# First weight pieces, the first four tiles of x and the division of the top-k rounds in a fused decoder block on eight cores

## The chip, the cores and the metric

One Trainium2 chip; the same program runs on all 8 of its cores, each with its own block of 128 query rows. The time is device microseconds of the slowest core, from launch to end. All times of instructions are microseconds from the start of the core's span, and the span of one execution runs from its first to its last instruction.

## The reference

A decoder block over x of 1024 tokens by 1024 channels, float32. What matters here is its beginning and its indexer:

```python
def rms_norm(x, g):
    y = xf * lax.rsqrt(jnp.mean(xf * xf, axis=-1, keepdims=True) + EPS)
    return (y * g.astype(jnp.float32)).astype(x.dtype)
...
xn = rms_norm(h, norm_mix_g[l])
proj = jnp.einsum('bsd,dc->bsc', xn, w_in[l])      # q k v idx_q idx_k idx_w conv gates
...
dots = jnp.einsum('bqhd,bsd->bqhs', iqb.astype(jnp.float32), ikf)
score = jnp.einsum('bqhs,bqh->bqs', jax.nn.relu(dots), iwb)
score = jnp.where(causal[None], score, -jnp.inf)
top_val, top_idx = lax.top_k(score, topk)          # topk = 256
```

Attention runs over the 256 chosen keys of each query; then follow a short gated convolution, an output projection, a convolution feed-forward layer (2816 channels) and a last RMS norm.

## The kernel before

Each core needs keys and values of all 1024 tokens, and everything else for its own rows and a halo of two. x arrives transposed in eight tiles of 128 channels by 1024 tokens (512 KB each). The weights arrive in chunks of 8 blocks of 128 by 128 (512 KB).

**Products in three parts.** For the index key, the keys and the values, TensorE multiplies in a rounded format, so each operand is split into a high part (a rounded copy) and a low part (the rest), and a product is three matmuls (L554, L555, L556: high by high, low by high, high by low). ScalarE makes the high parts (of x times gain in L970, of early weights in L951, of other weights in L944), VectorE the low parts (of x in L1468, of early weights in L1443, of others in L433, some of them on GpSimd).

**The first stage.** SyncE's queue loads, in this order: blocks 0 to 3 of the index-key chunk, tile 0 of x in two halves of 512 tokens, blocks 0 to 3 of the first key chunk, tiles 1 and 2 of x in halves, blocks 4 to 7 of the two chunks, tiles 3 to 7 whole, then the index weights, four index-query chunks, constants. ScalarE and VectorE walk the tiles in the same order. Behind the high part of tile 2 come the high parts of the second weight halves; from tile 3 on ScalarE also squares the tile three back (L965), and from tile 4 on VectorE adds such a square to the running sum (L1462). The last three squares and sums follow the loop, on VectorE behind the product that makes `xo` (L1478). TensorE takes tile by tile: for tile k the index-key product, then that of the first key chunk, 12 matmuls of 512 columns. Then comes the first index-query chunk (L564, 16 matmuls), then `token_squares` (L616), which waits for all seven sums of `square_sum`, then the rest of the index queries, index weights and small transposes, all in one fixed order. Part of the same order on VectorE: behind the sums, the low part of the index key (L1485).

**The selection.** VectorE builds the scores (L1535) and then finds the 256 largest per query by 32 rounds; one round is a max of 8 (L1548) and a replacement of these 8 (L1549). Other VectorE work is put between the rounds by hand. Behind round 16 stands the masked maximum of the halo's logits (`hl`, L1600 and L1593); behind round 18 the reciprocal of the halo's sums (L1604), which waits for ScalarE's exponential of the same logits (L1128); behind round 19 the low part of the halo's probabilities (L1607). ScalarE scales the halo's probabilities by the reciprocal (`hp`, L1124) and TensorE transposes them (`hpt`, L786) when its convolution output chunks (L564 with `cv`) are done. Behind them TensorE goes on to the value products (64 groups of three matmuls), whose results ScalarE (L1148, L1149) and GpSimd (L1394) split.

The tensor engine's order is written out by hand in `schedule()`; `four_pairs` puts `token_squares` behind the first index-query chunk:

```python
            pe.wait_ge(xo_done, 1)
            four_pairs("iq", C_IQ, [token_squares, index_weights, small_transposes])
...
                take("ssq")
                pe.wait_ge(square_sum, SUMS)
```

Of the kernel before, what the change touches and what calls it, by code (L numbers as in the profile page):

```python
# [25 lines left out]
DT = D // P  # L26
# [27 lines left out]
C_IK = 0  # L54
C_IQ = 2
C_KEY = [1, 6, 7, 8]
# [24 lines left out]

DOWN_PARTS = {"dn_a": slice(0, HALF), "dn_b": slice(HALF, HALF + 256), "dn_c": slice(HALF + 256, D)}
LAST_DOWN = 4
HALVED_X = 3
EARLY_TILES = DOWN_PARTS["dn_c"].start // P
EARLY_DOWN = 6

# [4 lines left out]

EARLY_HALVES = [(C_IK, 0), (C_KEY[0], 0), (C_IK, 1), (C_KEY[0], 1)]
WHOLE = [c for c in SPLIT if c not in (C_IK, C_KEY[0])]
HALF_BLOCKS = [slice(0, 4), slice(4, 8)]


def lo_engine(c):  # L100
# [95 lines left out]
def build(nc, xT, gain_dram, iw_dram, wts, consts, cbias_dram, hbias_dram, gfin_dram, out_dram, hs_dram, rr_dram):  # L196
# [4 lines left out]
    SLOT, BEFORE, LAP = slots()  # L201
# [129 lines left out]
    with ctx:  # L331
        pair = [ctx.enter_context(nc.psum_tensor(f"pair{i}", [P, 2 * HALF], f32)) for i in range(4)]

        def sem(name):
            return ctx.enter_context(nc.semaphore(name))
# [2 lines left out]
        gfin_in, res_in = sem("gfin_in"), sem("res_in")  # L338
        iw_in = sem("iw_in")
        x_loaded = {(d, n): sem(f"x_loaded{d}_{n}") for d in range(DT) for n in range(2 if d < HALVED_X else 1)}  # L340
        early_loaded = {x: sem(f"early_loaded{x[0]}_{x[1]}") for x in EARLY_HALVES}
        w_loaded = {a: sem(f"w_loaded{a}") for a in sorted(set(SLOT.values()))}
        w_hi_done = sem("w_hi_done")
        early_hi, early_lo = sem("early_hi"), sem("early_lo")
# [60 lines left out]

        def wait_early_low(eng, c, half):

            eng.wait_ge(early_lo, EARLY_HALVES.index((c, half)) + 1)

        def wait_loaded(eng, c):  # L410

# [61 lines left out]
        @block.sync  # L473
        def _(sp):
            def load_chunk(c):
                s = SLOT[c]
                if BEFORE[c] is not None:

                    wait_output(sp, BEFORE[c])
                sp.dma_start(w_raw[s][:].rearrange("p a b -> p (a b)"), wts[c]).then_inc(w_loaded[s], 16)  # L480

            def load_half(c, n):
                s, b = SLOT[c], HALF_BLOCKS[n]
                sp.dma_start(w_raw[s][:, b].rearrange("p a b -> p (a b)"),
                             wts[c][:, b.start * P:b.stop * P]).then_inc(early_loaded[c, n], 16)

            def load_x(d):
                for n, cols in enumerate(input_loads(d)):
                    sp.dma_start(x_in[:, d, cols], xT[d][:, cols]).then_inc(x_loaded[d, n], 16)  # L489

            load_half(C_IK, 0)
            load_x(0)
            load_half(C_KEY[0], 0)
            load_x(1)
            load_x(2)
            load_half(C_IK, 1)
            load_half(C_KEY[0], 1)
            for d in range(3, DT):
                load_x(d)
            sp.dma_start(iw_raw[:].rearrange("p a b -> p (a b)"), iw_dram).then_inc(iw_in, 16)  # L500
            for p in range(HT):
                load_chunk(C_IQ + p)
            sp.dma_start(const[:], consts).then_inc(const_in, 16)
            sp.dma_start(cbias[:], cbias_dram).then_inc(cbias_in, 16)
            sp.dma_start(hbias[0:2], hbias_dram).then_inc(hbias_in, 16)
            for c in range(C_KEY[1], C_Q + 1):
                load_chunk(c)

            wait_evacuated(sp, "iwt")
            sp.dma_start(rr_dram, rr_row[0:ST]).then_inc(rr_stored, 16)  # L510
            sp.wait_ge(rr_stored, 16)
            sp.dma_start(rrms_bc[:], rr_dram.rearrange("t p -> (t p)").partition_broadcast(P)).then_inc(rrms_in, 16)
            for c in range(C_Q + 1, C_UP):
                load_chunk(c)

            wait_output(sp, ("o", HT - 1))
            for d in range(DT):
                sp.dma_start(x_res[:, d], xT[d][:, OWN + 2:S]).then_inc(res_in, 16)
            early = 0
            for c in range(C_UP, C_DN):  # L520
                load_chunk(c)
                if c == C_UP + DT:
                    sp.dma_start(gfin[:], gfin_dram).then_inc(gfin_in, 16)
                if early < EARLY_DOWN and c == C_UP + 20 + 4 * early:
                    load_chunk(C_DN + early)
                    early += 1
            for c in range(C_DN + EARLY_DOWN, N_CHUNKS):
                load_chunk(c)
            for n, cols in enumerate(HALVES):
                if n:  # L530
                    sp.wait_ge(result_done, 2)
                else:
                    sp.wait_ge(first_done, 1)
                sp.dma_start(out_dram[:, cols], result[:, cols]).then_inc(out_stored[n], 16)
            for n in range(2):
                sp.wait_ge(out_stored[n], 16)

        @block.tensor
        def _(pe):
# [60 lines left out]
            for n in range(5):  # L600
                T.matmul(psum("ssq")[:, 0:2 * NQ], warm[:, 0:P], warm[:], start=True, stop=True)

            for k in range(DT):
                if k % 4 == 0:
                    wait_early_low(pe, C_IK, k // 4)
                first_products("ik", C_IK, k, sum(len(input_steps(d)) for d in range(k)) + 1)
                if k % 4 == 0:
                    wait_early_low(pe, C_KEY[0], k // 4)
                first_products(("k", 0), C_KEY[0], k)

            def token_squares():
# [323 lines left out]
        def _(act):  # L935
# [8 lines left out]
                    A.copy(w_hi[SLOT[n]][:], w_raw[SLOT[n]][:]).then_inc(w_hi_done, 1)  # L944
                    split[0] += 1

            def hi_half(c, n):

                act.wait_ge(early_loaded[c, n], 16)
                b = HALF_BLOCKS[n]  # L950
                A.copy(w_hi[SLOT[c]][:, b], w_raw[SLOT[c]][:, b]).then_inc(early_hi, 1)  # L951

            def sqrt(dst, src):
# [3 lines left out]
            act.dma_start(gain[:], gain_dram).then_inc(gain_in, 16)  # L957
            act.wait_ge(ones_set, 2)
            A.activation(small[:, 40:41], ones[:, 0:1], ACT.Sqrt).then_inc(table_ready, 1)
            hi_half(C_IK, 0)  # L960
            act.wait_ge(gain_in, 16)

            def square(d):

                A.activation(sq[:, d], x_in[:, d], ACT.Square).then_inc(square_done, 1)  # L965

            for d in range(DT):
                for cols in input_steps(d):
                    wait_x(act, d, cols)
                    A.activation(xg_hi[:, d, cols], x_in[:, d, cols], ACT.Copy,  # L970
                                 scale=gain[:, d:d + 1]).then_inc(gained_hi, 1)
                if d == 0:
                    hi_half(C_KEY[0], 0)
                if d == 2:
                    hi_half(C_IK, 1)
                    hi_half(C_KEY[0], 1)
                if d >= 3:
                    square(d - 3)
            act.wait_ge(iw_in, 16)
            A.copy(iw_st[:, :, 0:ROW], iw_raw[:]).then_inc(iw_hi_done, 1)  # L980
            for d in range(DT - 3, DT):
                square(d)

            wait_output(act, "ik")
# [434 lines left out]
        def _(dve):  # L1419
# [17 lines left out]
                        low_part(dve, WHOLE[low[0]])  # L1437
                    low[0] += 1

            def lo_half(c, n):  # L1440
                dve.wait_ge(early_hi, EARLY_HALVES.index((c, n)) + 1)
                s, b = SLOT[c], HALF_BLOCKS[n]
                V.tensor_tensor(w_lo[s][:, b], w_raw[s][:, b], w_hi[s][:, b].bitcast(f32),  # L1443
                                ALU.subtract).then_inc(early_lo, 1)

# [6 lines left out]
                step(newton, V.tensor_scalar(t, t, -0.5, 1.5, ALU.mult, ALU.add))  # L1452


            lo_half(C_IK, 0)
            dve.wait_ge(gain_in, 16)
            gained = 0

            def add_square(d):

                dve.wait_ge(square_done, d + 1)
                step(square_sum, V.tensor_tensor(sq[:, 0], sq[:, 0], sq[:, d], ALU.add))  # L1462

            for d in range(DT):
                for cols in input_steps(d):
                    gained += 1
                    dve.wait_ge(gained_hi, gained)
                    V.scalar_tensor_tensor(xg_lo[:, d, cols], x_in[:, d, cols], gain[:, d:d + 1],  # L1468
                                           xg_hi[:, d, cols].bitcast(f32),
                                           ALU.mult, ALU.subtract).then_inc(gained_lo, 1)  # L1470
                if d == 0:
                    lo_half(C_KEY[0], 0)
                if d == 2:
                    lo_half(C_IK, 1)
                    lo_half(C_KEY[0], 1)
                if d >= 4:
                    add_square(d - 3)
            V.tensor_tensor(xo[:], x_in[:, :, OWN:S], gain[:].unsqueeze(2).to_broadcast([P, DT, NT]),  # L1478
                            ALU.mult).then_inc(xo_done, 1)
            for d in range(DT - 3, DT):  # L1480
                add_square(d)

            dve.wait_ge(ik_hi_done, 1)
# [101 lines left out]
            for a, rows in enumerate((slice(0, HD), slice(HD, P))):  # L1585
                V.tensor_copy(diagonal[rows, a::2, LOW_ROW:LOW_ROW + HQ:NH],
                              q_lo[rows, :, 0:2]).then_inc(q_blocks_done, 1)
            topk_rounds(13, 17)

            def masked_max(name, dst, src, mask, m):  # L1590

# [7 lines left out]

            step(hmask_done, V.tensor_tensor(hmask[0:HQ], hmask[0:HQ], psum("hl")[LOW_ROW:LOW_ROW + HQ], ALU.add))  # L1600
            masked_max("hl", hp[0:HQ], psum("hl")[0:HQ], hmask[0:HQ], negmax[0:HQ, NH:NH + 1])
            topk_rounds(17, 19)
            dve.wait_ge(hexp_done, 1)
            step(hrecip_done, V.reciprocal(recips[0:HQ, NH:NH + 1], sums[0:HQ, NH:NH + 1]))  # L1604
            topk_rounds(19, 20)
            dve.wait_ge(hpt_hi_done, 1)
            V.tensor_tensor(hpt_lo[:].rearrange("p t q h -> p (t q h)"), psum("hpt")[:, 0:P],  # L1607
                            hpt_hi[:].rearrange("p t q h -> p (t q h)").bitcast(f32),
# [232 lines left out]
```

## Time and profile before

| | |
|---|---|
| median of 3 runs | 360.26 us (359.85 to 360.34) |
| the profiled execution | 359.8 us, of which the slowest core's span is 357.9 |
| spans of the 8 cores | 356.6 to 357.9 us |
| mean granted TensorE clock | 0.996 to 0.999 of full speed |
| TensorE busy (matmuls) | 347.0 us, 97% of the span |
| VectorE busy | 281.0 us, 79% |
| ScalarE busy | 157.6 us, 44% |
| GpSimd busy | 106.1 us, 30% |
| HBM read | 74.29 MB |

The profile is of one execution, its page that of the slowest core (core 4). Matmuls are pipelined: one of 512 columns is shown with 0.39 us and the next one starts 0.23 us after it. L12 is line 12 of the kernel before.

### The profile page before, as it was taken

Reading aid. Unit: us, or ns where it says so; the run is one execution under the profiler, and the core shown is the slowest. Engines: PE = TensorE matmul, PEld = TensorE weight load, DVE = VectorE, ACT = ScalarE, POOL = GpSimd, SP = SyncE. Lnnn points to the kernel's source line nnn. Section 1 sums busy time; section 2 is a strip of 40 time slices with the busy share of each in tenths; the row PEclk is TensorE's granted clock in tenths of the full one; section 3 lists DMA queues with packets and bytes.
Section 4 is the critical chain, followed back from the end, with each engine's and each line's share of the span. In section 5 each row is a group of like instructions: output and inputs, shape, how many; then the busy total and the mean of one; then the engine's idle time right before and its main releaser. Section 6 shows DMA issues by size and latency. Waiting matters only on the chain.

```text
span 357.9 us, 6309 instructions; the slowest of 8 cores (356.6 to 357.9 us)
## 1 busy us (share of the span) xinstructions
PE 347.0 (97%) x2498; PEld 321.6 (90%) x2498; DVE 281.0 (79%) x519; ACT 157.6 (44%) x242; POOL 106.1 (30%) x89
## 2 busy tenths in 40 slices
PE   8899999999999999999999999999999999999993
PEld 7688867789999998999988999999999999999983
DVE  2699689999999998999848884315777887886964
ACT  4796564532573227200488871133101122316932
POOL 0000102699799907700480000023002222220000
PEclk9999999999999999999999999999999999999999
DMA  7995430376999944033369425899999999679921
GB/s 157 349 328 180 144 118 3 117 224 196 293 298 335 324 191 171 2 117 117 119 197 297 136 80 161 241 341 327 309 312 326 347 333 329 212 211 274 318 80 60
DMA packets 23845, 77.61 MB, mean 217 GB/s; under 512 B 2812, under 2 KB 4612, under 8 KB 23688
## 3 DMA queue, kind: packets, MB, share of 16 engines
q1 hardware_dynamic: 22340, 73.78, 65.1%
q10 hardware_dynamic: 1476, 3.43, 3.3%
q8 instruction: 20, 0.33, 0.5%
q14 instruction: 9, 0.07, 0.1%
HBM read 74.29 MB, written 0.54 MB: 209 GB/s over the span
## 4 chain that ended last, share of the span: by engine, by line
PE 59%; DVE 28%; ACT 4%; DMA 3%; issue 2%; POOL 2%; SPq 1%; DVEq 0%; ACTq 0%; POOLq 0%
PE pair L564 32%; PE pair L554 7%; PE pair L555 7%; PE pair L556 7%; DVE score L1549 7%; DVE top L1548 7%; DMA x_in<-xT_dram 3%; DVE score L1535 3%; DVE rank_out L1564 2%; DVE tie_out L1568 2%; DVE rank_out L1566 2%; PE pair L831 2%; POOL v_st L1394 2%; PE pair L818 1%; SPq L489 1%
## 5 line engine op out<-in xcount | busy, mean ns | idle before, releaser
L564 PE MATMUL pair<-hg,w_raw 128*128 128x130 f32 x704 | 79.1, 274 | 0.0
L564 PEld LDWEIGHTS pair<-hg,w_raw 128*128 128x128 f32 x704 | 78.9, 190 | 0.0
L564 PE MATMUL pair<-xo,w_raw 128*128 128x130 f32 (+1 forms) x576 | 67.2, 276 | 0.5 <-ACT v_st L1149 0.5
L564 PEld LDWEIGHTS pair<-xo,w_raw 128*128 128x128 f32 x576 | 65.8, 191 | 1.3 <-ACT v_st L1149 1.0
L433 POOL TENSOR_TENSOR w_lo<-w_raw,w_hi 128x1024 fp32r<-128x1024 f32 x10 | 23.6, 2366 | 66.3 <-ACT w_hi L944 66.3
L1548 DVE MAX8 top<-score 128x8 f32<-128x1024 f32 x32 | 39.3, 1227 | 1.0
L1549 DVE MATCH_REPLACE8 score<-top,score 128x1024 f32<-128x1024 f32 x32 | 38.7, 1209 | 0.0
L554 PE MATMUL pair<-xg,w_hi 128*128 128x512 f32 (+1 forms) x81 | 32.4, 400 | 2.1 <-DVE w_lo L1443 1.2
L555 PE MATMUL pair<-xg,w_hi 128*128 128x512 f32 (+1 forms) x81 | 31.4, 387 | 0.0
L556 PE MATMUL pair<-xg,w_lo 128*128 128x512 f32 (+1 forms) x81 | 31.4, 387 | 0.0
L944 ACT CAST w_hi<-w_raw 128x1024 fp32r<-128x1024 f32 x29 | 29.5, 1047 | 2.8 <-DMA w_raw<-wts_dram 2.8
L1224 ACT ACTIVATE sg<-y 128x256 f32<-128x256 f32 x11 | 4.6, 417 | 57.6 <-DVE y L1715 57.6
L1708 DVE TENSOR_SCALAR y<-upm,const 128x128 f32<-128x128 f32 x44 | 23.5, 576 | 0.8
L433 DVE TENSOR_TENSOR w_lo<-w_raw,w_hi 128x1024 fp32r<-128x1024 f32 x19 | 22.1, 1218 | 2.5 <-ACT w_hi L944 2.4
L554 PE MATMUL pair<-w_hi,xg 128*128 128x448 f32 x64 | 23.5, 367 | 0.0
L555 PE MATMUL pair<-w_lo,xg 128*128 128x448 f32 x64 | 23.4, 365 | 0.0
L556 PE MATMUL pair<-w_hi,xg 128*128 128x448 f32 x64 | 23.4, 365 | 0.0
L554 PEld LDWEIGHTS pair<-xg,w_hi 128*128 128x128 f32 x81 | 15.2, 188 | 8.2 <-DVE xg L1468 1.9
L554 PE MATMUL pair<-w_hi,u_hi 128*128 128x256 f32 (+1 forms) x66 | 21.2, 321 | 0.1
L555 PE MATMUL pair<-w_lo,u_hi 128*128 128x256 f32 (+1 forms) x66 | 21.1, 320 | 0.0
L556 PE MATMUL pair<-w_hi,u_lo 128*128 128x256 f32 (+1 forms) x66 | 21.0, 317 | 0.0
L1148 ACT ACTIVATE v_f<-pair,rr 128x448 f32<-128x448 f32 x8 | 5.1, 635 | 30.0 <-PE pair L556 27.7
(252 smaller groups left out, 644.2 us busy)
## 6 DMA issues: line engine op xcount, KB each, us to landing
w_raw<-wts_dram SPq DMA_DIRECT2D x125, 512.0 KB, 8.0
x_in<-xT_dram SPq DMA_DIRECT2D x5, 512.0 KB, 10.7
k_st<-k_lo ACTq DMA_DIRECT2D x8, 256.0 KB, 5.8
x_in<-xT_dram SPq DMA_DIRECT2D x6, 256.0 KB, 7.9
w_raw<-wts_dram SPq DMA_DIRECT2D x4, 256.0 KB, 7.4
s_bc<-hs_dram ACTq DMA_DIRECT2D x1, 1024.0 KB, 4.2
x_res<-xT_dram SPq DMA_DIRECT2D x8, 65.0 KB, 3.3
cbias<-cbias_dram SPq DMA_DIRECT2D x1, 512.0 KB, 17.1
```

The lines of the kernel that those rows point to most:

```text
L433: who.tensor_tensor(w_lo[s][:], w_raw[s][:], w_hi[s][:].bitcast(f32), ALU.subtract).then_inc(w_lo_done[lo_engine(c)], 1)
L554: T.matmul(out, a_hi, b_hi, start=first, stop=False)
L555: T.matmul(out, a_hi, b_lo, start=False, stop=False)
L556: return T.matmul(out, a_lo, b_hi, start=False, stop=last)
L564: last = T.matmul(out, w_raw[s][:, first_block + k], x[:, k, cols], start=k == 0, stop=k == blocks - 1)
L831: last = T.matmul(psum(name)[:, a * HALF:a * HALF + 2 * NQ], v_st[:, t, 2 * p + a].rearrange("p x d -> p (x d)"), pt[:, p % 2, t, a].rearr ...
L944: A.copy(w_hi[SLOT[n]][:], w_raw[SLOT[n]][:]).then_inc(w_hi_done, 1)
L1394: G.tensor_tensor(v_st[:, t, 0:VH, 1], by_head(v_f[t % 2][:]), v_st[:, t, 0:VH, 0].bitcast(f32), ALU.subtract).then_inc(v_lo_done, 1)
L1535: V.scalar_tensor_tensor(score[:], rel[:, hh % 2], iw_tok[:, hh:hh + 1], cbias[:] if hh == 0 else score[:], ALU.mult, ALU.add))
L1548: step(topk_step, V.max(top8[:], score[:]))
L1549: step(topk_step, V.match_replace(score[:], top8[:], score[:], TAKEN))
L1708: V.tensor_scalar(dst[:, m], src[:, m, 2:NQ], tap(m, 2), None, ALU.mult).then_inc(tap2_done, 1)
```

## The change

The first two weight chunks are loaded, and split, in three pieces of 2, 2 and 4 blocks instead of two halves of 4 blocks. The new load order is: piece 0 of the index-key chunk, tile 0, piece 0 of the first key chunk, tile 1, pieces 1 of both, tiles 2 and 3, pieces 2 of both, tiles 4 to 7. Tile 3 is now loaded and split in halves too. ScalarE and VectorE take pieces 1 behind tile 1 and pieces 2 behind tile 3. Squares start one tile later: at tile 4 on ScalarE, and sums at tile 5 on VectorE, so that four of each, not three, follow the loop. TensorE waits for weight pieces at tiles 0, 2 and 4. In the selection, one round moves from before the halo's masked maximum (rounds 13 to 15 instead of 13 to 16 stand ahead of it), and the reciprocal now stands behind round 17, the low part of the halo's probabilities behind round 19 as before. The number of rounds stays 32.

```diff
-HALVED_X = 3
+HALVED_X = 4
...
-EARLY_HALVES = [(C_IK, 0), (C_KEY[0], 0), (C_IK, 1), (C_KEY[0], 1)]
+EARLY_PIECES = [(c, n) for n in range(3) for c in (C_IK, C_KEY[0])]
...
-HALF_BLOCKS = [slice(0, 4), slice(4, 8)]
+PIECE_BLOCKS = [slice(0, 2), slice(2, 4), slice(4, 8)]
...
-            load_half(C_IK, 0)
+            load_piece(C_IK, 0)
             load_x(0)
-            load_half(C_KEY[0], 0)
+            load_piece(C_KEY[0], 0)
             load_x(1)
+            load_piece(C_IK, 1)
+            load_piece(C_KEY[0], 1)
             load_x(2)
-            load_half(C_IK, 1)
-            load_half(C_KEY[0], 1)
-            for d in range(3, DT):
+            load_x(3)
+            load_piece(C_IK, 2)
+            load_piece(C_KEY[0], 2)
+            for d in range(4, DT):
                 load_x(d)
...
+            first_blocks = [b.start for b in PIECE_BLOCKS]
             for k in range(DT):
-                if k % 4 == 0:
-                    wait_early_low(pe, C_IK, k // 4)
+                if k in first_blocks:
+                    wait_early_low(pe, C_IK, first_blocks.index(k))
...
                 if d == 0:
-                    hi_half(C_KEY[0], 0)
-                if d == 2:
-                    hi_half(C_IK, 1)
-                    hi_half(C_KEY[0], 1)
-                if d >= 3:
-                    square(d - 3)
+                    hi_piece(C_KEY[0], 0)
+                if d in (1, 3):
+                    hi_piece(C_IK, (d + 1) // 2)
+                    hi_piece(C_KEY[0], (d + 1) // 2)
+                if d >= 4:
+                    square(d - 4)
...
-            for d in range(DT - 3, DT):
+            for d in range(DT - 4, DT):
                 square(d)
...
                 if d == 0:
-                    lo_half(C_KEY[0], 0)
-                if d == 2:
-                    lo_half(C_IK, 1)
-                    lo_half(C_KEY[0], 1)
-                if d >= 4:
-                    add_square(d - 3)
+                    lo_piece(C_KEY[0], 0)
+                if d in (1, 3):
+                    lo_piece(C_IK, (d + 1) // 2)
+                    lo_piece(C_KEY[0], (d + 1) // 2)
+                if d >= 5:
+                    add_square(d - 4)
...
-            for d in range(DT - 3, DT):
+            for d in range(DT - 4, DT):
                 add_square(d)
...
-            topk_rounds(13, 17)
+            topk_rounds(13, 16)
...
-            topk_rounds(17, 19)
+            topk_rounds(16, 18)
             dve.wait_ge(hexp_done, 1)
             step(hrecip_done, V.reciprocal(recips[0:HQ, NH:NH + 1], sums[0:HQ, NH:NH + 1]))
-            topk_rounds(19, 20)
+            topk_rounds(18, 20)
```

## Rows read from the trace of the kernel before

**Rows 1.** The page of core 4, busy time; below it spans of cores 0, 4, 7.

```profile
PE 347.0 (97%) x2498; PEld 321.6 (90%) x2498; DVE 281.0 (79%) x519; ACT 157.6 (44%) x242; POOL 106.1 (30%) x89
...
core 0: 357.8 us, clock 0.996
...
core 4: 357.9 us, clock 0.999
...
core 7: 357.3 us, clock 0.997
```

**Rows 2.** Timeline of TensorE, core 4: start, duration, idle before, its releaser.

```profile
18.20 0.50 PE L554 MATMUL pair<-xg,w_hi 128*128 128x512 f32 x1 [0.46 <-DVE xg L1468]
...
31.95 1.95 PE L564 MATMUL pair<-xo,w_raw 128*128 128x130 f32 x16
33.73 1.85 PE L616 MATMUL pair<-ones,sq 128*128 128x1 f32 x16
```

**Rows 3.** Timeline of ScalarE, then VectorE, core 4, from tile 3 on.

```profile
15.67 1.15 ACT L970 ACTIVATE xg<-x_in,gain 128x1024 fp32r<-128x1024 f32 x1 [1.23 <-DMA x_in<-xT_dram]
...
17.67 1.13 ACT L970 ACTIVATE xg<-x_in,gain 128x1024 fp32r<-128x1024 f32 x1
...
16.86 1.28 DVE L1468 SCALAR_TENSOR_TENSOR xg<-x_in,gain,xg 128x1024 fp32r<-128x1024 f32 x1 [1.64 <-ACT xg L970]
18.84 1.28 DVE L1468 SCALAR_TENSOR_TENSOR xg<-x_in,gain,xg 128x1024 fp32r<-128x1024 f32 x1 [0.70 <-ACT xg L970]
20.04 1.22 DVE L1462 TENSOR_TENSOR sq<-sq 128x1024 f32<-128x1024 f32 x1
...
29.84 3.74 DVE L1462 TENSOR_TENSOR sq<-sq 128x1024 f32<-128x1024 f32 x3
```

**Rows 4.** Load of tile 4 by itself, core 4, then core 0: issue, landing.

```profile
L489 SPq DMA_DIRECT2D x_in<-xT_dram x1: 711/711/711, 7.0 to 7.0; - x1
DMA to landing us min/median/max: 10.1/10.1/10.1
...
L489 SPq DMA_DIRECT2D x_in<-xT_dram x1: 432/432/432, 6.8 to 6.8; - x1
DMA to landing us min/median/max: 10.9/10.9/10.9
```

**Rows 5.** Timeline of ScalarE, core 0: tile 3.

```profile
15.95 1.15 ACT L970 ACTIVATE xg<-x_in,gain 128x1024 fp32r<-128x1024 f32 x1 [1.50 <-DMA x_in<-xT_dram]
```

**Rows 6.** Loads of tile 7 and of the index weights (128 KB), core 4.

```profile
L489 SPq DMA_DIRECT2D x_in<-xT_dram x1: 738/738/738, 9.1 to 9.1; - x1
DMA to landing us min/median/max: 13.6/13.6/13.6
...
L500 SPq DMA_DIRECT2D iw_raw<-iw_dram x1: 446/446/446, 9.9 to 9.9; - x1
DMA to landing us min/median/max: 13.1/13.1/13.1
```

**Rows 7.** Timeline of VectorE, ScalarE and TensorE, core 4, around the halo's probabilities.

```profile
131.81 1.21 DVE L1600 TENSOR_TENSOR hmask<-hmask,pair 16x1024 f32<-16x1024 f32 x1
...
139.54 1.15 ACT L1124 ACTIVATE hp<-hp,recips 16x1024 f32<-16x1024 f32 x1 [0.69 <-DVE recips L1604]
...
129.16 3.73 PE L564 MATMUL pair<-xo,w_raw 128*128 128x130 f32 x32
132.73 7.33 PE L564 MATMUL pair<-cv,w_raw 128*128 128x130 f32 x64
140.84 0.64 PE L786 MATMUL pair<-const,hp 16*128 16x16 f32 x8 [0.78 <-ACT hp L1124]
```

**Rows 8.** The same place of TensorE in core 7.

```profile
133.42 7.33 PE L564 MATMUL pair<-cv,w_raw 128*128 128x130 f32 x64
140.74 0.64 PE L786 MATMUL pair<-const,hp 16*128 16x16 f32 x8
```

**Rows 9.** Timeline of VectorE, core 4: the first masked maximum behind the selection.

```profile
181.66 1.23 DVE L1593 CUSTOM_DVE_ANT_0 probs<-pair,score 128x1024 f32<-128x1024 f32 x1 [4.24 <-PE pair L809]
```

More of the change, by code:

```diff
@@ L340, in build @@
         x_loaded = {(d, n): sem(f"x_loaded{d}_{n}") for d in range(DT) for n in range(2 if d < HALVED_X else 1)}
-        early_loaded = {x: sem(f"early_loaded{x[0]}_{x[1]}") for x in EARLY_HALVES}
+        early_loaded = {x: sem(f"early_loaded{x[0]}_{x[1]}") for x in EARLY_PIECES}
         w_loaded = {a: sem(f"w_loaded{a}") for a in sorted(set(SLOT.values()))}
@@ L406, in wait_early_low @@
         def wait_early_low(eng, c, half):
-            eng.wait_ge(early_lo, EARLY_HALVES.index((c, half)) + 1)
+            eng.wait_ge(early_lo, EARLY_PIECES.index((c, half)) + 1)
         def wait_loaded(eng, c):
@@ L480, in load_chunk, with load_piece @@
                 sp.dma_start(w_raw[s][:].rearrange("p a b -> p (a b)"), wts[c]).then_inc(w_loaded[s], 16)
-            def load_half(c, n):
-                s, b = SLOT[c], HALF_BLOCKS[n]
+            def load_piece(c, n):
+                s, b = SLOT[c], PIECE_BLOCKS[n]
                 sp.dma_start(w_raw[s][:, b].rearrange("p a b -> p (a b)"),
@@ L601, in _ @@
                 T.matmul(psum("ssq")[:, 0:2 * NQ], warm[:, 0:P], warm[:], start=True, stop=True)
+            first_blocks = [b.start for b in PIECE_BLOCKS]
             for k in range(DT):
-                if k % 4 == 0:
-                    wait_early_low(pe, C_IK, k // 4)
+                if k in first_blocks:
+                    wait_early_low(pe, C_IK, first_blocks.index(k))
                 first_products("ik", C_IK, k, sum(len(input_steps(d)) for d in range(k)) + 1)
-                if k % 4 == 0:
-                    wait_early_low(pe, C_KEY[0], k // 4)
+                if k in first_blocks:
+                    wait_early_low(pe, C_KEY[0], first_blocks.index(k))
                 first_products(("k", 0), C_KEY[0], k)
@@ L945, in hi_upto, with hi_piece @@
                     split[0] += 1
-            def hi_half(c, n):
+            def hi_piece(c, n):
                 act.wait_ge(early_loaded[c, n], 16)
-                b = HALF_BLOCKS[n]
+                b = PIECE_BLOCKS[n]
                 A.copy(w_hi[SLOT[c]][:, b], w_raw[SLOT[c]][:, b]).then_inc(early_hi, 1)
@@ L959, in _ @@
             A.activation(small[:, 40:41], ones[:, 0:1], ACT.Sqrt).then_inc(table_ready, 1)
-            hi_half(C_IK, 0)
+            hi_piece(C_IK, 0)
             act.wait_ge(gain_in, 16)
@@ L1438, in lo_upto, with lo_piece @@
                     low[0] += 1
-            def lo_half(c, n):
-                dve.wait_ge(early_hi, EARLY_HALVES.index((c, n)) + 1)
-                s, b = SLOT[c], HALF_BLOCKS[n]
+            def lo_piece(c, n):
+                dve.wait_ge(early_hi, EARLY_PIECES.index((c, n)) + 1)
+                s, b = SLOT[c], PIECE_BLOCKS[n]
                 V.tensor_tensor(w_lo[s][:, b], w_raw[s][:, b], w_hi[s][:, b].bitcast(f32),
```

2 lines of the change are left out of this document (1 added, 1 removed).

## The prediction

> **What bounds the kernel now.** I read the page first. TensorE is busy 97% of the span [rows 1], so a change can shorten the time only where TensorE waits, or by moving a wait. The list of waits and TensorE's own timeline then give the few places where it does. In the first stage it stands several times for an input; the stall that decides is the last, before tile 3, whose first matmul starts at 18.20 after 0.46 idle [rows 2]. From there to 31.95 it works without a gap, five tiles at 2.75 us each, and everything earlier is forgotten. Around the halo's probabilities it stands 0.78 us for ScalarE's scaling [rows 7]. Those two places are what the two halves of the change aim at. Third, I followed what else the end of the first stage waits for: the squares. VectorE ends its last sum at 29.84 + 3.74 = 33.58 [rows 3], and TensorE starts `token_squares`, which needs it, at 33.73 [rows 2]. The slack there is 0.15 us, of which a handoff takes about 0.06 (VectorE's part of tile 3 ends at 18.14, the matmul starts at 18.20). TensorE and the squares are both tied to the landing of tile 3, and arrive together.
>
> **The first stage, TensorE's side.** Tile 3 is now ahead of 256 KB of weight pieces that used to precede it, and in halves, so its first half needs neither the last 256 KB of the tile nor ScalarE and VectorE for a whole tile. TensorE's wait at tile 3 goes. Counting its stall as idle 0.46 plus 0.16 for a drained pipeline (the last 512-column matmul is shown with 0.39, the pitch is 0.23), that alone would bring TensorE to its first index-query chunk 0.62 us earlier. The next input that is late is tile 4, still whole. Its bytes stand behind the same 3.1 MB as before, so it lands as before: in core 4 at 7.0 + 10.1 = 17.1 [rows 4]. Add ScalarE 1.15, VectorE 1.3 and the handoff: TensorE can start it at 19.6, before 18.20 + 2.75 = 20.95. So TensorE could be done with the first products at 19.6 + 4 x 2.75 = 30.6 instead of 31.95. If only that counted, the stage would be 1.3 us shorter.
>
> **The first stage, VectorE's side.** It doesn't only that count. The squares now start one tile later. Before, with A3 the time at which ScalarE starts tile 3 (15.67), the sums end at A3 + 17.9. Now, with A4 for tile 4: VectorE starts its part of tile 4 at A4 + 1.17; no sum follows it; tile 5 can't start on VectorE before 1.98 later, as ScalarE puts a square between two tiles (16.86 to 18.84 [rows 3]); from there on the work is what followed 18.84 before, gapless, 14.74 us, less one tile step (18.84 to 20.04, 1.20). The sums end at A4 + 1.17 + 1.98 + 13.54 = A4 + 16.7. So compared with before they end (A4 - A3) - 1.2 later, and TensorE starts `token_squares` (A4 - A3) - 1.3 later once the slack of 0.09 is used. A4 is the landing of tile 4: ScalarE has been idle by then. In core 4 this gives 17.1 - 15.67 - 1.3 = +0.15; in core 0, 6.8 + 10.9 = 17.7 against 15.95, so +0.45 [rows 4, 5]. TensorE, ready for it between 32.4 and 33.1, stands 0.8 to 1.5 us at L616. The 1.3 us are turned into a new wait, and a little more is lost: 0.3 us, between -0.1 (tile 4 1.2 us behind tile 3) and +0.7 (2.0 us; ScalarE started tile 4 2.00 after tile 3 without waiting, so it had landed by then [rows 3]).
>
> **The added loads.** Two more weight pieces, one more half of x, and four pieces with rows of 1 KB. The three more issues (about 0.45 us each on SP's queue) lie under the 10 us from issue to landing [rows 4]; without that cover they would cost 1.4. Small rows: the index weights, 128 KB with rows of 1 KB, land at 23.0, tile 7, ahead of them in the queue, at 22.7 [rows 6]. 0.3 us for 128 KB is what its bytes take, so I price the small rows at 0; were each of the four to cost its 0.3 again, tile 4 would land 1.2 later. The Trainium skill speaks against such pieces ("DMA: Bandwidth & Descriptors", Bandwidth: it wants transfers batched to 1 MiB or more). By its fit of 2 us and bytes over 436e3 for each transfer, a piece by itself would take 2.3 us by that estimate, and two more of them, not overlapped, would put tile 4 over 4 us later; the trace doesn't agree, with 0.3 us between the landings of neighbours in a full queue.
>
> **The rounds.** One round, two instructions, is 2.6 us and moves from ahead of the masked maximum to behind it. In core 4 the maximum's first step then could start at 131.81 - 2.6 = 129.2; `hl` is done when TensorE goes on, at 129.16 plus its pipeline [rows 7], so it starts there at 129.3. The reciprocal comes early enough that ScalarE's scaling no longer waits 0.69 for it, and starts at 138.85, right behind its weight copy. TensorE's transposes then start 7.32 behind the first convolution output chunk, as in core 7, which had no such wait (133.42 to 140.74 [rows 8]): 140.05 instead of 140.84, a gain of 0.79. In core 0 the wait was 0.52, in core 7 none. A second effect is possible: from the start of that chunk to the end of the span core 4 takes 357.9 - 132.73 = 225.2, core 7 357.3 - 133.42 = 223.9 [rows 1, 7, 8], so up to 1.3 can hang on the wait. I take 1.0 for core 4, 0.5 for core 0, 0 for core 7. VectorE itself is not shorter, and needn't be: behind the selection it stands 4.24 us for TensorE [rows 9], which covers the 0.8 that TensorE gains; if that cover were gone, nothing would be gained here.
>
> **The sum.** Core 4: 357.9 + 0.15 - 1.0 = 357.05. Core 0: 357.8 + 0.45 - 0.5 = 357.75. Core 7: 357.3 + 0.3 (the middle) = 357.6. The slowest counts, and before four cores stood at 357.8 or above. I take 357.5, 0.4 less than 357.9. The profiled execution took 359.8, 1.9 more than its span and 0.5 less than the median of the runs, 360.26. I take the difference off the median: 359.9.
>
> **The rivals.**
>
> *Most of it comes through.* The squares' bound is light: tile 4 lands 1.2 behind tile 3, the first stage costs nothing, and the slowest core is one that had the halo's wait. The gain is then 0.8 to 1.3: 359.2. For it: core 4's -1.0 and only +0.15. Against it: cores like 7, without the wait, were only 0.6 below the slowest, and now set the end. Chance 0.27.
>
> *The first stage gains its 1.3 us.* This would need the squares to end early, which nothing in the sum above allows unless tile 4 lands over a microsecond earlier, though its bytes ahead are the same. With the rounds: 360.26 - 1.3 - 0.8 = 358.2. Chance 0.06.
>
> *Slower, by the squares.* Tile 4 lands late in some core, by small pieces or by loads that crowd each other. From A4 - A3 = 1.3 on, each microsecond goes straight into TensorE's wait at L616; slower than before by 0.2% (0.7 us) needs A4 - A3 = 2.5 in a core without the halo's wait, where even core 0 showed 1.75. With the 1.2 us for small rows it would be 0.3 + 1.2 - 0.4 = +1.1: 361.4. Chance 0.13.
>
> *The rounds do nothing.* ScalarE's exponential or its weight copy is then late instead, or a core without the wait is the slowest. The first stage's +0.3 alone stands: 360.5. Inside the forecast's class; chance 0.14.
>
> **How the numbers follow.** 0.2% is 0.72 us, about what a measurement of this kernel can tell from no change. The forecast, a gain of 0 to 0.7, has 0.40. Same: 0.40 + 0.14, 0.54 in all. Faster: 0.27 + 0.06, 0.33. Slower: 0.13. The likeliest case alone ranges from 359.5 to 360.3. The range of 8 in 10 takes in the first rival down to 358.9 and part of the slower one up to 360.9.
>
> **What would show it.** In the profile after: TensorE has no wait before tile 3, and the second index-key piece is never waited for; tile 4 is waited for at most shortly; a new wait of about 0.8 to 1.5 us stands before `token_squares`, released by VectorE's sum of squares, which ends at about 33.9 in a typical core; the wait for `hp` is gone in all cores; `hmask` starts right behind `hl`. I am wrong if `token_squares` starts well before 33.7, if tile 4 lands over 2 us behind the old landing of tile 3, or if the wait for `hp` stays.

## The result, and the profile after

The changed kernel takes 363.3 us (median of 6 runs, 362.06 to 364.39) against 360.3 for the kernel before on the same chip. The ratio is 1.0086, 95% interval 1.0057 to 1.0114: about 3.1 us slower. The forecast was 359.9, with 0.13 for slower, and its range ended at 360.9. Executions in which one die ran at a lower granted clock and more than 1% longer are left out of all ratios here and below.

The changed kernel's line numbers are 3 or 4 higher: L616 is now L620, L564 L567, L1462 L1466, L1468 L1472, L489 is the same. The spans of all cores come first, with the mean granted clock; [rows 1] had 357.8, 357.9 and 357.3 for cores 0, 4, 7.

```profile
core 0: 358.3 us, clock 0.993
core 1: 358.9 us, clock 0.993
core 2: 358.8 us, clock 0.993
core 3: 358.4 us, clock 0.997
core 4: 358.9 us, clock 0.993
core 5: 360.2 us, clock 0.994
core 6: 358.3 us, clock 0.998
core 7: 362.3 us, clock 0.990
```

This execution took 364.39, the longest of the six. One core sets its time, core 7, and its clock is the lowest; in the other five executions the slowest were cores 7, 3, 1, 1 and 6. TensorE's timeline, first in core 4 (start, duration, idle before it and its releaser), answers to [rows 2]:

```profile
20.15 0.47 PE L557 MATMUL pair<-xg,w_hi 128*128 128x512 f32 x1 [0.92 <-DVE xg L1472]
...
31.16 1.95 PE L567 MATMUL pair<-xo,w_raw 128*128 128x130 f32 x16
34.30 1.95 PE L620 MATMUL pair<-ones,sq 128*128 128x1 f32 x16 [1.20 <-DVE sq L1466]
```

The wait before tile 3 is gone. A wait of 0.92 us before tile 4 has come, and one of 1.20 before `token_squares`. The same in core 7, with what follows:

```profile
22.00 0.47 PE L557 MATMUL pair<-xg,w_hi 128*128 128x512 f32 x1 [1.98 <-DVE xg L1472]
...
33.01 1.95 PE L567 MATMUL pair<-xo,w_raw 128*128 128x130 f32 x16
36.15 2.35 PE L620 MATMUL pair<-ones,sq 128*128 128x1 f32 x16 [1.20 <-DVE sq L1466]
38.36 3.81 PE L567 MATMUL pair<-xo,w_raw 128*128 128x130 f32 x16
41.82 2.08 PE L661 MATMUL pair<-xg,iw_st 128*48 128x260 f32 x8
43.70 2.27 PE L567 MATMUL pair<-xo,w_raw 128*128 128x130 f32 x16
```

Read the first two L567 lines with x16. Ahead of the wait, 16 matmuls of 130 columns take 1.95; behind it as many take 3.81. From `token_squares` on nothing stands idle. The busy table by stretches says why (columns: the stretch, its length, busy time and instructions of TensorE, its weight loads, VectorE, ScalarE, GpSimd; then the granted clock, the DMA share and GB/s). Core 7, then core 3, which waited 1.23 at the same place:

```profile
34.00:36.00 2.00, 0.95 (x9) 0.76 (x7) 1.97 (x2) 0.21 (x1) 0.00 (x0) 1.00 1.02 356
36.00:38.00 2.00, 1.85 (x15) 1.85 (x15) 1.93 (x3) 1.75 (x2) 0.66 (x2) 0.88 0.28 113
38.00:40.00 2.00, 2.00 (x10) 2.00 (x10) 0.79 (x3) 1.22 (x2) 0.00 (x0) 0.50 0.00 0
40.00:42.00 2.00, 2.00 (x12) 1.99 (x11) 0.85 (x5) 0.00 (x0) 0.00 (x0) 0.50 0.00 0
42.00:44.00 2.00, 2.00 (x11) 1.88 (x10) 0.00 (x0) 1.32 (x2) 0.00 (x0) 0.50 0.29 94
44.00:46.00 2.00, 2.00 (x17) 1.79 (x16) 1.92 (x5) 0.00 (x0) 0.00 (x0) 0.91 0.45 168
```

```profile
36.00:38.00 2.00, 2.00 (x19) 2.00 (x19) 1.69 (x3) 0.81 (x2) 0.00 (x0) 1.00 0.09 35
38.00:40.00 2.00, 2.00 (x20) 1.99 (x19) 0.88 (x5) 1.82 (x4) 0.00 (x0) 1.00 0.06 14
```

In core 7 the granted clock is 0.50, the lower of the two levels (1.2 GHz), for 6.8 us: 10 to 12 matmuls in 2 us instead of 20. Summed over the stretch, one minus the clock is 3.41 us. Cores 1, 2, 4 and 5 lose 1.71 us each in the same way; cores 3 and 6 lose nothing; core 0 had its half clock earlier, at 8 to 12 us, for 1.7. In the profiled execution of the kernel before no core was below 1.00 there.

ScalarE and VectorE of core 4, answering to [rows 3]:

```profile
17.54 1.15 ACT L974 ACTIVATE xg<-x_in,gain 128x1024 fp32r<-128x1024 f32 x1 [1.93 <-DMA x_in<-xT_dram]
```

```profile
18.72 1.28 DVE L1472 SCALAR_TENSOR_TENSOR xg<-x_in,gain,xg 128x1024 fp32r<-128x1024 f32 x1 [2.08 <-ACT xg L974]
20.71 1.28 DVE L1472 SCALAR_TENSOR_TENSOR xg<-x_in,gain,xg 128x1024 fp32r<-128x1024 f32 x1 [0.70 <-ACT xg L974]
...
29.25 5.00 DVE L1466 TENSOR_TENSOR sq<-sq 128x1024 f32<-128x1024 f32 x4
```

The sums end at 34.25, 16.7 behind ScalarE's start of tile 4 at 17.54, and they do so in all eight cores. That start is late: forecast was 17.1. The load of tile 4 by itself, core 4 and then core 7, answers to [rows 4]:

```profile
L489 SPq DMA_DIRECT2D x_in<-xT_dram x1: 679/679/679, 8.2 to 8.2; - x1
...
DMA to landing us min/median/max: 9.3/9.3/9.3
```

```profile
L489 SPq DMA_DIRECT2D x_in<-xT_dram x1: 580/580/580, 8.2 to 8.2; - x1
...
DMA to landing us min/median/max: 11.2/11.2/11.2
```

It is issued 1.2 later than before (7.0) and lands at 17.5 and 19.4. Last, the halo's probabilities in core 4, against [rows 7]: the first convolution output chunk, and 7.32 behind its start, without a wait, the transposes.

```profile
135.24 7.33 PE L567 MATMUL pair<-cv,w_raw 128*128 128x130 f32 x64
142.56 0.64 PE L790 MATMUL pair<-const,hp 16*128 16x16 f32 x8
```

### The profile page after: what moved, and what is told of

It reads as the page before. It is cut to its first block, busy times and chain, and to the rows that moved or that the text cites. A ratio compares the mean times of both kernels' runs of the same rounds, so it can differ in the third digit from the quotient of the medians.

```text
span 362.3 us, 6319 instructions; the slowest of 8 cores (358.3 to 362.3 us)
## 1 busy us (share of the span) xinstructions
PE 350.7 (97%) x2498; PEld 325.4 (90%) x2498; DVE 281.8 (78%) x522; ACT 158.0 (44%) x245; POOL 106.0 (29%) x89
## 4 chain that ended last, share of the span: by engine, by line
PE 79%; DVE 7%; ACT 4%; DMA 3%; issue 2%; SPq 2%; POOL 2%; DVEq 0%; ACTq 0%; POOLq 0%
PE pair L567 46%; PE pair L557 9%; PE pair L559 8%; PE pair L558 8%; DMA x_in<-xT_dram 3%; DVE sq L1466 2%; PE pair L835 2%; POOL v_st L1398 2%; SPq L489 1%; DVE score L1539 1%; DVE xg L1472 1%; PE pair L782 1%; PE pair L822 1%; SPq L484 1%; ACT v_f L1152 1%
## 5 line engine op out<-in xcount | busy, mean ns | idle before, releaser
L567 PE MATMUL pair<-hg,w_raw 128*128 128x130 f32 x704 | 79.1, 274 | 0.0
L567 PEld LDWEIGHTS pair<-hg,w_raw 128*128 128x128 f32 x704 | 78.9, 190 | 0.0
L567 PE MATMUL pair<-xo,w_raw 128*128 128x130 f32 (+1 forms) x576 | 69.1, 281 | 0.2 <-ACT v_st L1153 0.2
L567 PEld LDWEIGHTS pair<-xo,w_raw 128*128 128x128 f32 x576 | 68.0, 196 | 0.9 <-ACT v_st L1153 0.4
L557 PE MATMUL pair<-xg,w_hi 128*128 128x512 f32 (+1 forms) x81 | 32.3, 399 | 2.7 <-DVE xg L1472 2.6
L558 PE MATMUL pair<-w_lo,u_hi 128*128 128x256 f32 (+1 forms) x66 | 20.9, 317 | 0.0
L559 PEld LDWEIGHTS pair<-xg,w_lo 128*128 128x128 f32 x81 | 15.2, 188 | 3.2
```

The costliest lines, as they stand in the source:

```text
L557: T.matmul(out, a_hi, b_hi, start=first, stop=False)
L558: T.matmul(out, a_hi, b_lo, start=False, stop=False)
L559: return T.matmul(out, a_lo, b_hi, start=False, stop=last)
L567: last = T.matmul(out, w_raw[s][:, first_block + k], x[:, k, cols], start=k == 0, stop=k == blocks - 1)
```

## The experiments

One theory stood at the start, **A**: the new wait before `token_squares`, and the fall of the granted clock behind it, are the loss. Its rivals: the new loads cost it in some other way, or the rounds do. All times are medians; ratios are to the kernel before on the same chip, with their 95% interval. "Half clock" means a core whose granted clock falls to 0.50 between 34 and 46 us; "tile 4" is the end of its load, median of eight cores. The last three columns are read from one profiled execution of each kernel.

| kernel | ratio | stands before `token_squares`, us | half clock | tile 4, us |
|---|---|---|---|---|
| before | | under 0.2 | 0 of 8 | 17.3 |
| changed | 1.0086 (1.0057 to 1.0114) | 1.12 to 1.24 | 5 of 8 | 18.1 |
| rounds alone | 1.0008 (0.9985 to 1.0031) | under 0.2 | 0 | 17.3 |
| loads alone | 1.0085 (1.0063 to 1.0107) | 1.19 to 1.23 | 8 | 17.9 |
| changed, 7 filling matmuls | 1.0059 (1.0037 to 1.0082) | 0.35 to 0.69 | 5 | 18.3 |
| changed, 12 filling matmuls | 1.0018 (0.9996 to 1.0040) | none | 0 | 18.1 |
| changed, squares put back | 1.0028 (1.0013 to 1.0042) | 0.40 to 0.44 | 4 | 18.1 |
| the same, tile 3 whole | 1.0016 (1.0002 to 1.0030) | 0.41 to 0.45 | 6 | 18.1 |
| before, squares one tile later | 1.0048 (1.0024 to 1.0071) | up to 0.36 | 4 | 17.1 |
| changed, `token_squares` later | 1.0010 (0.9994 to 1.0026) | none | 0 | 18.3 |
| before, rounds, `token_squares` later | 0.9991 (0.9969 to 1.0013) | none | 0 | 17.8 |
| halves of four blocks, tile 3 ahead | 1.0017 (0.9999 to 1.0035) | up to 0.44 | 5 | 17.5 |
| the same, `token_squares` later | 0.9959 (0.9941 to 0.9978) | none | 0 | 17.6 |
| before, rounds, second halves split | 0.9995 (0.9964 to 1.0027) | under 0.2 | 0 | 17.4 |

**The rounds alone.** The kernel before with

```diff
-            topk_rounds(13, 17)
+            topk_rounds(13, 16)
...
-            topk_rounds(17, 19)
+            topk_rounds(16, 18)
...
-            topk_rounds(19, 20)
+            topk_rounds(18, 20)
```

> The kernel before with the new division of the top-k rounds alone. Theory A (the loss comes from the first stage: a wait before token_squares and a fall of TensorE's clock behind it; the rounds are innocent): the wait of about 0.8 us for the halo's scaling is gone, no core shows a clock below full level from 30 to 45 us, and the time is 0.3 to 0.9 us below before, a ratio of 0.9975 to 0.9995. Rival R (the new division itself costs, as the masked maximum now waits for hl and the rounds behind it shift): a ratio above 1.002.

Measured 361.16 against 360.81. No core waits for `hp`, and from `token_squares` to the end every core takes 322.8 to 323.4, where cores with the wait had taken 323.8 to 324.2. The slowest core hardly profits: 357.6 against 357.9. Over all executions in the ratio, the cores' mean span falls from 357.7 to 357.3, and the slowest core's, 359.2 against 358.9, doesn't. The interval of the ratio still leaves room for a gain of 0.5 us.

**The loads alone.** The changed kernel with the three lines of rounds put back.

> The changed kernel with the old division of the rounds: the loads, pieces and later squares alone. Theory A: all of the loss is here. Every core waits 1.1 to 1.3 us before token_squares, some of the eight cores show TensorE at half clock for 3 us or more behind it, and the time is 3 to 4.5 us above before, a ratio of 1.008 to 1.012 (the changed kernel's 1.0086 plus what the rounds gave). Rival R: less than half of the loss, a ratio below 1.004.

363.89: the whole loss is here. All eight cores stand about 1.2 us and then all eight have the half clock, cores 0 and 6 for 6.8 us. The wait of 0.5 to 0.8 us for `hp` is back in seven cores, and the ratio, 1.0085, can't be told from the 1.0086 with it gone. The cores' mean span over all executions can: 360.2, and 359.3 with it gone.

**Seven filling matmuls.** TensorE gets work while it would stand; its result is not used.

```diff
                 take("ssq")
+                for n in range(7):
+                    T.matmul(psum("ssq")[:, 0:2 * NQ], warm[:, 0:P], warm[:], start=True, stop=True)
                 pe.wait_ge(square_sum, SUMS)
```

> The changed kernel with 7 matmuls of 260 columns on constant data put ahead of the wait of token_squares, into the bank that token_squares then overwrites: about 1.1 us of work in the 1.2 us in which TensorE stood idle. The squares are as late as in the changed kernel. Theory A (half of the loss is the clock that falls behind the idle time): the half clock behind 36 us is gone or rare, and the time falls by 1.5 to 3 us against the changed kernel, a ratio to before of 1.001 to 1.004. Rival L (the whole loss is the lateness of the squares and of tile 4; the clock falls anyway, or costs nothing): no change, a ratio of 1.007 to 1.010.

362.72, a smaller return than expected. They fill only 0.5 to 0.8 of the 1.2 us, and the clock falls all the same in five cores. So the experiment had not removed what it meant to remove.

**Twelve filling matmuls.** The same with 12 instead of 7.

> The changed kernel with 12 matmuls of 260 columns (their result is not used) ahead of the wait before token_squares, where 7 had left 0.35 to 0.69 us of standing. token_squares is not to start earlier, 0 to 0.3 us later. Theory A (standing and the clock that falls behind it are two costs, the second only where TensorE has stood): no wait of over 0.2, no half clock between 36 and 45 us in any core, but the 1.2 us by which the sums are late stay: 361.8 to 362.8 us, ratio 1.002 to 1.005 to the kernel before. Rival W (the fall comes from the 16 one-column matmuls, wait or not): half clock in as many cores as with 7 matmuls (5 of 8), ratio 1.005 to 1.008.

361.3, ratio 1.0018: just below what Theory A gave. Core 3, the timeline and then two stretches:

```profile
32.12 1.95 PE L568 MATMUL pair<-xo,w_raw 128*128 128x130 f32 x16
33.83 1.67 PE L620 MATMUL pair<-warm 128*128 128x260 f32 x12
35.34 1.84 PE L623 MATMUL pair<-ones,sq 128*128 128x1 f32 x16
37.04 2.03 PE L568 MATMUL pair<-xo,w_raw 128*128 128x130 f32 x16
```

```profile
32.00:36.00 4.00, 4.00 (x37) 3.96 (x35) 3.90 (x4) 2.79 (x3) 0.66 (x2) 1.00 0.81 251
36.00:40.00 4.00, 4.00 (x37) 3.99 (x37) 2.39 (x8) 2.32 (x5) 0.00 (x0) 1.00 0.01 3
```

`token_squares` starts as late as in the changed kernel (34.6 to 35.9 over the cores, against 34.2 to 36.2), so the useful work is no earlier. Only the standing is gone, and with it every half clock behind it: the chunk behind `token_squares` takes 2.03, and 0.0086 - 0.0018 = 0.0068, about 2.4 us, comes back. This is the clearest split of the loss: most of it, some 2.4 of 3.1 us, goes with the clock and not with the late sums. The size is loose, as the two intervals together leave 1.2 to 3.7. That the clock is what came back can be read from every execution: one minus the mean granted clock, times the span, is 2.5 us per core in the changed kernel, 1.2 with 12 fillers, and 1.1 to 1.2 in the kernel before. The 16 one-column matmuls, which a rival blamed, are still there.

**The squares put back** to follow tile 3, in the changed kernel.

```diff
-                if d >= 4:
-                    square(d - 4)
+                if d >= 3:
+                    square(d - 3)
...
-                if d >= 5:
-                    add_square(d - 4)
+                if d >= 4:
+                    add_square(d - 3)
```

> The changed kernel with the old order of the squares: ScalarE squares from tile 3 on and VectorE adds from tile 4 on, three of each behind the loop. Loads and pieces are the changed ones. Theory A: VectorE's first sum fills the idle time between tiles 4 and 5, the sums end about 1.2 us earlier relative to tile 4, TensorE's wait before token_squares shrinks to 0.3 us or less, the half clock goes, and the time is at or below before, a ratio of 0.995 to 1.002. Rival L2 (late landings of tile 4, up to 19.4 us, are the loss, whatever the squares do): a ratio above 1.004.

361.65: two thirds of the loss go. The expectation took the wait to vanish; 0.4 is left, since tile 4 is late, and it is enough. Cores 3 and 7 of this one execution are alike up to there:

```profile
34.03 1.95 PE L620 MATMUL pair<-ones,sq 128*128 128x1 f32 x16 [0.41 <-DVE sq L1466]
35.84 3.07 PE L567 MATMUL pair<-xo,w_raw 128*128 128x130 f32 x16
38.56 1.88 PE L661 MATMUL pair<-xg,iw_st 128*48 128x260 f32 x8
```

```profile
34.11 1.95 PE L620 MATMUL pair<-ones,sq 128*128 128x1 f32 x16 [0.44 <-DVE sq L1466]
35.91 2.03 PE L567 MATMUL pair<-xo,w_raw 128*128 128x130 f32 x16
37.70 1.21 PE L661 MATMUL pair<-xg,iw_st 128*48 128x260 f32 x8
```

Core 3 falls to the half clock, core 7 doesn't. From `token_squares` to the end the four cores that fall take 324.73 on the mean, the four others 323.13: 1.6 us, what the clock lost (1.71).

**The squares one tile later, in the kernel before.** The reverse edit, with loads and rounds untouched.

> The kernel before, loads and rounds untouched; only the squares and their sums start one tile of x later, as in the changed kernel. Theory A (a wait before token_squares, and the fall of the granted clock behind it, cost the time): tile 4 is there at 17.1 to 17.7, the sums end 16.7 later, at 33.8 to 34.4, so a wait of 0.2 to 0.7 us comes before token_squares, and behind it the granted clock goes to 0.50 in some cores, for 3.4 us. 360.8 to 362.4 us, ratio 1.001 to 1.006. Rival L (the new order of the loads itself makes the run longer, not the wait): no half clock, ratio 0.999 to 1.001.

362.5, ratio 1.0048. The loads aren't needed for the loss. `token_squares` starts at 33.05 to 34.69, before at 33.16 to 34.41: hardly later. Yet four cores have the half clock behind it. In core 4 the standing is so short that the profile prints none, 2.07 from the chunk's start to `token_squares` where [rows 2] had 1.78:

```profile
31.75 1.95 PE L564 MATMUL pair<-xo,w_raw 128*128 128x130 f32 x16
33.82 1.95 PE L616 MATMUL pair<-ones,sq 128*128 128x1 f32 x16
35.63 3.45 PE L564 MATMUL pair<-xo,w_raw 128*128 128x130 f32 x16
```

**`token_squares` behind the second index-query chunk,** in TensorE's program and in the planner's order; loads and squares as changed.

```diff
-    o = ["ik", ("k", 0), ("w", C_IQ), "ssq", ("w", C_IQ + 1), "iw", ...
+    o = ["ik", ("k", 0), ("w", C_IQ), ("w", C_IQ + 1), "ssq", "iw", ...
...
-            four_pairs("iq", C_IQ, [token_squares, index_weights, small_transposes])
+            four_pairs("iq", C_IQ, [lambda: None, squares_and_weights, small_transposes])
```

> The changed kernel with token_squares moved behind the second index-query chunk, on TensorE's order and in the planner; everything else as it is, the loads too. Theory A: the sums still end at tile 4 plus 16.7, 34.5 to 36, but TensorE has other work then: no wait of 1.2 us, no half clock between 36 and 45 us in any core, and 1.2 plus 1.7 us of the slowest cores come back: 359.8 to 361.2 us, ratio 0.998 to 1.002 to the kernel before. Rival L: the loads cost it in another way, ratio 1.005 to 1.009 as for the changed kernel, with the half clock still there or a new wait for the weights. Rival P (16 one-column matmuls bring the clock down wherever they stand): half clock behind them in some cores all the same, ratio 1.003 to 1.006.

361.16, ratio 1.0010: wait and fall are gone together. Core 3 of it:

```profile
32.46 3.73 PE L567 MATMUL pair<-xo,w_raw 128*128 128x130 f32 x32
36.03 1.84 PE L620 MATMUL pair<-ones,sq 128*128 128x1 f32 x16
```

**The same order in the kernel before with the new rounds.**

> The kernel before with the new division of the top-k rounds and with token_squares behind the second index-query chunk. There was no wait before token_squares and no half clock in the kernel before, so Theory A expects nothing: ratio 0.997 to 1.002, like the rounds alone (1.0008). Rival P: half clock behind the one-column matmuls in their new place in some cores, ratio 1.003 to 1.006. Rival O (the squares' place costs something of its own, the inverse square roots come too late for the index queries): a new wait for them, ratio above 1.004.

360.92, as expected: where there was no wait, moving `token_squares` gives nothing that can be measured.

**Halves of four blocks.** The kernel before with only the fourth tile halved and moved ahead, and the new rounds; no pieces of two. ScalarE and VectorE take the second halves behind tile 3, as the loads now come (not shown in the cut, like the rounds).

```diff
-HALVED_X = 3
+HALVED_X = 4
...
+            load_x(3)
             load_half(C_IK, 1)
             load_half(C_KEY[0], 1)
-            for d in range(3, DT):
+            for d in range(4, DT):
```

> The kernel before with the fourth tile of x in halves and ahead of the second halves of the two early chunks, the halves left whole (four blocks, 256 KB), squares as before, new rounds. Against the changed kernel with the squares put back (361.65 us, ratio 1.0028, tile 4 started by ScalarE at 18.1 to 18.9, wait before token_squares 0.40 to 0.44) it leaves out only the pieces of two blocks. Theory S (the two more issues and the rows of 1 KB make tile 4 late): tile 4 starts 0.7 to 1.0 earlier, at 17.2 to 18.0; ratio 0.998 to 1.001. Rival C (the half of tile 3 and chance make it late): tile 4 at 18.1 to 18.9 again, ratio 1.002 to 1.004.

Tile 4 lands at 17.5, not 18.1, though one core has it at 19.0; the half clock is in five cores. 361.38, between what the two theories gave.

**The same with `token_squares` later.**

> The kernel before with the fourth tile of x in halves and ahead of the second halves of the early chunks (left whole), the squares' place as before, the new rounds, and token_squares behind the second index-query chunk. If the two costs found (wait with clock fall, and tile 4 late by the pieces of two) are all there is, both are out here: tile 4 started at 17.1 to 18.6, no wait before token_squares, no half clock at 36 to 45: ratio 0.996 to 1.000. Rival (tile 4 is late enough even so that TensorE stands before it for what it gained at tile 3): ratio 0.999 to 1.003.

359.95 against 361.08, ratio 0.9959: faster than the kernel before, and the only kernel here whose interval lies below 1. TensorE, core 4:

```profile
31.02 3.73 PE L565 MATMUL pair<-xo,w_raw 128*128 128x130 f32 x32
34.59 1.84 PE L617 MATMUL pair<-ones,sq 128*128 128x1 f32 x16
36.30 1.14 PE L658 MATMUL pair<-xg,iw_st 128*48 128x260 f32 x8
```

It starts the index queries at 31.02, where [rows 2] had 31.95: in this core the gain of the first stage is there, and nothing takes it back. Five cores have spans of 355.6 to 356.1; cores 0, 1 and 3, with a half clock between 8 and 16 us, 358.2, 358.3 and 356.7. In these three the index queries start at 32.3 to 33.8, so that the mean of the eight starts, 32.0, is that of the kernel before: in this execution these three cores lost what the other five gained.

**The second halves split in the old place.** Two issues of two blocks for each second half, behind tile 2.

```diff
+                for b in [HALF_BLOCKS[0]] if n == 0 else [slice(4, 6), slice(6, 8)]:
+                    sp.dma_start(w_raw[s][:, b]..., wts[c][:, b.start * P:b.stop * P])...
```

> The kernel before with the new rounds, and the second half of each early chunk (four blocks) loaded by two issues of two blocks, in the same place: the two more issues and 512 KB in rows of 1 KB, but behind tile 2 instead of ahead of it. Tile 3 and tile 4 landed at 15.7 and 17.3 on the mean of the cores of the kernel before, tile 4 at 18.2 in the changed kernel. Theory E (small pieces cost the queue only where it is just filling, ahead of tiles 0 to 2): tile 3 lands within 0.2 of before, ratio 0.999 to 1.002. Theory I (each piece of two blocks costs the queue 0.1 to 0.2 wherever it stands): tile 3 and tile 4 land 0.4 to 0.6 later, TensorE waits as much longer at tile 3, ratio 1.001 to 1.003.

Tile 4 at 17.4, one core at 21.5; ratio 0.9995. Four issues in rows of 1 KB cost nothing there, apart from that core, which single executions of other kernels show too (20.9 with the loads of before). Tile 4 is issued at 8.5 there (median of the cores), as late as the 8.4 of the changed kernel and later than the 6.9 of the kernel before: the later issue isn't what makes it land late.

**Tile 3 whole, in its new place,** in the changed kernel with the squares put back (`HALVED_X = 3`).

> The changed kernel with the squares put back and tile 3 loaded whole, in one issue instead of two, in its new place ahead of the last pieces. Against the changed kernel with the squares put back (ratio 1.0028, tile 4 started at 18.1 to 18.9) it leaves out the one more half. Theory H (the half of tile 3 is 0.3 to 0.5 of what makes tile 4 late): tile 4 at 17.6 to 18.5, on the mean 0.3 to 0.5 earlier; the wait before token_squares smaller by as much only where the squares follow tile 4. Rival: tile 4 as late as with the half, 18.0 to 18.9 (the pieces of two alone do it). Ratio 1.000 to 1.004 in both.

Tile 4 lands at 18.1 with it halved or whole, and the wait is 0.41 to 0.45 as before (ratio 1.0016): the half costs nothing that shows, and Theory H is not borne out.

## Why the prediction was wrong

**The step that failed: the wait at L616 was priced as a wait.** The forecast had TensorE "stands 0.8 to 1.5 us at L616", and it stands 1.12 to 1.24. But it counted that as idle time alone, traded against the wait removed, and took the same matmuls behind it to cost the same. They ran at the half clock in five cores of eight, which cost 1.71 us in four of them and 3.41 in core 7. Filled with idle work, the same late sums cost 0.0018; left standing, 0.0086. Over the runs here, the half clock behind `token_squares` came in 13 of 16 cores that stood 1.1 to 1.3 us (the changed kernel and the loads alone), in 5 of 8 that stood 0.35 to 0.69 behind the fillers, and in 19 of 28 in which `token_squares` started 2.04 to 2.39 behind the start of its chunk. It came in none of the 28 where that was 1.78 to 2.00, and in none of the 32 of the four kernels with no wait there (12 fillers, or `token_squares` later). The Trainium skill ("TensorE: Matmul & The Clock Gate", A second HAM failure mode: psum-queue depth-cycling) tells of a kernel in which frequent short idles between groups of matmuls made the clock swing between its two levels and cost throughput. The trace agrees that idles as short as these (0.21 to 1.23 us where the profile prints one) can be followed by the lower level; here it was one such idle, behind those for the first tiles. The prediction never asked whether the clock could move: it was 1.00 throughout this stretch in the kernel before.

On the mean of the eight cores of the two profiled executions, `token_squares` starts 1.17 later (forecast 0.3), the half clock behind it costs 1.28 (forecast nothing), and the rest behind it is 0.72 shorter: 359.26 against 357.52. So the first stage was mis-sized by 0.9, and the clock was left out. With the half clock gone by 12 fillers the kernel was still at 1.0018, where 0.9990 was forecast.

**Tile 4 lands as before: missed by 0.8.** The median of the cores goes from 17.3 to 18.1, with 19.4 in core 7. Order and bytes ahead of it were as the prediction said; the small pieces, priced at 0, were not. With halves of four it is 17.5 and 17.6, with the pieces of two ahead of tile 2 it is 17.9 to 18.3 in seven kernels, and with as many small pieces behind tile 2 17.4. The four kernels with the load order of before have medians of 17.1 to 17.8, so of the 0.8 about 0.6 go with the small pieces, and the other 0.2 are within what one execution differs from the next. The 0.3 us between neighbours at the end of the queue [rows 6] was thus the wrong row for pieces at its beginning. The rule weighed in the prediction ("DMA: Bandwidth & Descriptors", Bandwidth, of the Trainium skill) had the right sign; the estimate of over 4 us worked out from its fit is not what the runs show.

**Sums at A4 + 16.7: right** in all eight cores, and with the rest of the working the core sums can be redone. Core 4: 357.05 forecast, + 0.42 for `token_squares` at 34.30 instead of 33.88, + 1.71 for the clock, - 0.28 that are left over, put down to the rounds (1.28 and not 1.0; alone they gave this core 1.19): 358.9, its measured span. Core 7: `token_squares` 1.74 later than before, forecast 0.3, and 3.26 more behind it, of which 3.41 are the clock: 362.3. So core 7, the shortest of the three before, sets the time of this execution.

**TensorE at tile 3 and 4: half right.** No wait at tile 3. "Waited for at most shortly" was wrong for tile 4: 0.43 to 1.98 in six cores, so core 4 was done with the first products at 31.16 instead of 30.6. The mean of the cores is 31.8, after 32.0 before: of the 1.3 us hoped for from this side, 0.2 came.

**The rounds: right in the core, hardly to be seen in the kernel.** The wait for `hp` is gone everywhere, the transposes start 7.32 behind the chunk as said, and with the rounds alone the cores that had the wait gain 0.7 to 1.2. The kernel's ratio is then 1.0008 (0.9985 to 1.0031): a core without the wait was nearly as slow. The forecast had this as a rival with 0.14.

**The rival "slower, by the squares"** had the place and the direction, at 361.4. Its price went by the wait alone, with 1.2 us for small rows where 0.6 were measured; the clock would have had to be in it.

## What to carry to other kernels

When a change puts a new wait into an engine that had none, look at the granted clock behind the places where the kernel already waits, and price the wait with a half-clock stretch behind it (here 1.7 us or more, in 37 of the 52 cores that stood for some 0.3 to 1.2 us), above all on eight cores, where one that falls can set the time. A late input can be met with other work in program order: here moving one small consumer behind the next chunk gave back what the wait had cost. Price a load by neighbours from the same part of the queue, its beginning or its end.

## What was not expected, and what stays open

A wait of 0.4 us was followed by a loss of 1.6 us in four cores of an execution and by none in the other four. Why one core falls and another with the same wait doesn't is not shown. Nor is why core 7, two cores of the loads alone, and one with seven fillers, stayed at the half clock for 6.8 us instead of 3.4. Half clock between 7 and 19 us, behind the waits for the first tiles, appeared in one or two cores of six kernels and in three cores of the fastest one; what it would give to fill those waits was not tried. That pieces of two ahead of tile 2 make tile 4 late by 0.6 is measured, as a difference of medians of single executions; by what mechanism is open. Single cores land tile 4 at 19 to 21.5 in some executions with any of the load orders.
